# Split-weight passes on TensorE with their columns in descending order

**Profiler page.** The page is one execution under the profiler, slowest core; times in us unless marked ns, Lnnn a source line. Parts: engine busy times, 40 slices in busy tenths (PEclk is TensorE's granted clock), DMA queues, the critical chain, the costliest instruction groups (busy, mean ns, idle before and its releaser), DMA issues.

```text
span 3563.4 us, 49689 instructions
## 1 busy us (share of the span) xinstructions
PE 3435.1 (96%) x19988; PEld 2982.4 (84%) x19988; DVE 2382.9 (67%) x3005; ACT 993.5 (28%) x1716; POOL 2042.8 (57%) x1100
## 2 busy tenths in 40 slices
PE   7999899999999999999999999999999999999997
PEld 7899789999999879977778778878887875788886
DVE  6787898877833578888888863386336765743435
ACT  4406442312110241654232110111114444322201
POOL 4355334655766645533566766677665662466674
PEclk9999999999999999999999999999999999999998
DMA  3122111222323322211223432343335441223332
GB/s 137 60 89 78 48 48 66 83 89 96 126 89 100 111 68 89 81 55 56 83 86 106 147 127 101 100 147 127 100 104 203 142 154 52 91 94 100 101 106 71
DMA packets 96898, 348.29 MB, mean 98 GB/s; under 512 B 10848, under 2 KB 13152, under 8 KB 93664
## 3 DMA queue, kind: packets, MB, share of 16 engines
q1 hardware_dynamic: 80064, 289.44, 24.7%
q10 hardware_dynamic: 16672, 56.70, 4.2%
HBM read 322.32 MB, written 23.79 MB: 97 GB/s over the span
## 4 chain that ended last, share of the span: by engine, by line
PE 75%; DVE 18%; ACT 3%; issue 2%; DMA 1%; POOL 0%; ACTq 0%; DVEq 0%; POOLq 0%
PE acc L521 23%; PE acc L522 22%; PE acc L524 22%; DVE cu L2088 3%; PE acc L783 1%; PE aux L835 1%; DVE ptmp L2291 1%; PE acc L864 1%; PE aux L710 1%; DVE pap L2291 1%; DVE fpr L1821 1%; DVE mtmp L1875 1%; DVE pcp L2291 1%; PE aux L690 1%; PE aux L754 1%
## 5 line engine op out<-in xcount | busy, mean ns | idle before, releaser
L494 POOL TENSOR_SCALAR whi<-raw 128x1024 fp32r<-128x1024 f32 x548 | 624.9, 1140 | 1447.0 <-PE acc L524 1425.9
L496 POOL TENSOR_TENSOR wlo<-raw,whi 128x1024 fp32r<-128x1024 f32 x548 | 1418.0, 2588 | 45.7
L521 PE MATMUL acc<-nhi_s,whi 128*128 128x512 f32 x1568 | 619.8, 395 | 19.6 <-DVE fpr L1818 6.1
L524 PE MATMUL acc<-nhi_s,wlo 128*128 128x512 f32 x1568 | 612.0, 390 | 0.0
L522 PE MATMUL acc<-nlo_s,whi 128*128 128x512 f32 x1568 | 612.0, 390 | 0.0
L521 PE MATMUL acc<-bhi,whi 128*128 128x264 f32 (+1 forms) x1864 | 555.9, 314 | 12.3 <-ACT tqg L1149 5.5
L522 PE MATMUL acc<-blo,whi 128*128 128x264 f32 (+1 forms) x1864 | 542.0, 307 | 0.0
L524 PE MATMUL acc<-bhi,wlo 128*128 128x264 f32 (+1 forms) x1864 | 447.0, 306 | 0.0
L521 PEld LDWEIGHTS acc<-bhi,whi 128*128 128x128 f32 x1864 | 354.1, 190 | 43.4 <-issue 10.5
L521 PEld LDWEIGHTS acc<-nhi_s,whi 128*128 128x128 f32 x1568 | 295.3, 188 | 92.7 <-issue 13.5
L522 PEld LDWEIGHTS acc<-blo,whi 128*128 128x128 f32 x1864 | 353.8, 190 | 14.9
(11 more groups left out here) (410 smaller groups left out, 5865.1 us busy)
## 6 DMA issues: line engine op xcount, KB each, us to landing
raw<-in_w SPq DMA_DIRECT2D x548, 512.0 KB, 3.3
kept_cp<-pcp ACTq DMA_DIRECT2D x4, 1280.0 KB, 6.4
cp<-kept_cp ACTq DMA_DIRECT2D x4, 1280.0 KB, 10.2
kept_ap<-pap ACTq DMA_DIRECT2D x4, 1024.0 KB, 6.1
kept_cs<-pcs ACTq DMA_DIRECT2D x4, 1024.0 KB, 6.4
ap__151<-kept_ap ACTq DMA_DIRECT2D x4, 1024.0 KB, 6.9
cs__162<-kept_cs ACTq DMA_DIRECT2D x4, 1024.0 KB, 6.8
merge_gates<-gout ACTq DMA_DIRECT2D x16, 256.0 KB, 2.2
```

The costliest lines, as they stand in the source:

```text
L494: pool.tensor_scalar(hi, w, 1.0, 0.0, ALU.mult, ALU.add).then_inc(sem("w_hi"), 1)
L496: pool.tensor_tensor(lo, w, hi.bitcast(F32), ALU.subtract).then_inc(sem("w_split"), 1)
L521: pe.matmul(acc[s][:, f, 0:TH], hi, xh[:, f * TH:(f + 1) * TH], start=a, stop=False)
L524: m = pe.matmul(acc[s][:, f, 0:TH], lo, xh[:, f * TH:(f + 1) * TH], start=False, stop=z)
```

**Timings so far.**

- time, median of 3 runs: 3560.92 us (3560.88 to 3561.52)
- the profiled execution: its own time: 3565.33 us
- its span in the trace: 3563.4 us
- mean granted TensorE clock: 0.987
- TensorE busy (matmul): 3435.1 us, 96% of the span
- TensorE weight loads, beside the matmuls: 2982.4 us, 84%
- VectorE busy: 2382.9 us, 67%
- GpSimd busy: 2042.8 us, 57%
- ScalarE busy: 993.5 us, 28%

**Task.**

```python
proj = jnp.einsum("btd,de->bte", n, w_in[l])
...
a = jax.nn.silu(jnp.einsum("btd,df->btf", f, w_ffn_gate[l])) * jnp.einsum("btd,df->btf", f, w_ffn_up[l])
h = h + jnp.einsum("btf,fd->btd", a, w_ffn_down[l])
```

**Change tried.** Each of the three passes takes its moving columns through a view that runs from the last to the first, and writes the PSUM columns through such a view, in `products` and in `short`. Cuts, order of passes and stationary operands stay as they are.

```diff
                     for f in range(T // TH):
-                        pe.matmul(acc[s][:, f, 0:TH], hi, xh[:, f * TH:(f + 1) * TH], start=a, stop=False)
-                        pe.matmul(acc[s][:, f, 0:TH], hi, xl[:, f * TH:(f + 1) * TH], start=False, stop=False)
+                        pe.matmul(acc[s][:, f, 0:TH][:, ::-1], hi, xh[:, f * TH:(f + 1) * TH][:, ::-1], start=a, stop=False)
+                        pe.matmul(acc[s][:, f, 0:TH][:, ::-1], hi, xl[:, f * TH:(f + 1) * TH][:, ::-1], start=False, stop=False)
                     for f in range(T // TH):
-                        m = pe.matmul(acc[s][:, f, 0:TH], lo, xh[:, f * TH:(f + 1) * TH], start=False, stop=z)
+                        m = pe.matmul(acc[s][:, f, 0:TH][:, ::-1], lo, xh[:, f * TH:(f + 1) * TH][:, ::-1], start=False, stop=z)
...
-                    pe.matmul(bank(n), hi, xh, start=j == 0, stop=False)
-                    pe.matmul(bank(n), hi, xl, start=False, stop=False)
-                    m = pe.matmul(bank(n), lo, xh, start=False, stop=j == nk - 1)
+                    pe.matmul(bank(n)[:, ::-1], hi, xh[:, ::-1], start=j == 0, stop=False)
+                    pe.matmul(bank(n)[:, ::-1], hi, xl[:, ::-1], start=False, stop=False)
+                    m = pe.matmul(bank(n)[:, ::-1], lo, xh[:, ::-1], start=False, stop=j == nk - 1)
```

**Estimate beforehand.** The prediction took TensorE's three passes over the split weights, 67% of the span and paced by their columns, as the bound. At 0 ns for each pass the change summed to 0 us, giving 3561 us, within 3552 to 3585 us.

**After the run.** The kernel now needs 0.81% more time.

| | before | after |
|---|---|---|
| time, median | 3561.22 us (3560.88 to 3566.78, 4 runs) | 3591.53 us (3590.14 to 3592.05, 4 runs) |
| ratio, 95% interval | | 1.0081 (1.0063 to 1.0098) |
| span of the profiled execution | 3563.4 us | 3589.8 us |
| TensorE busy (matmul) | 3435.1 us | 3468.7 us |
| mean granted TensorE clock | 0.987 | 0.990 |

The change costs 30 us, 0.8%. The instructions, their order and the bytes moved are the same in both traces.

A forecast was written before the change was run, and what follows sets the result against it.

The forecast's parts named there:

- What bounds the kernel: TensorE, through its three passes over the split weights, was said to hold 67% of the span.
- three passes over split weights: On TensorE: hi times high part, hi times low part, lo times high part; 23%, 22% and 22% of the chain.
- What the change moves: In every pass of a sum, only column read and PSUM write order turn; no instruction, byte or wait added or removed.
- a backward read is free: In the split-weight passes, reading moving columns backward was taken to cost nothing, judged from the state product of L922.
- 0 ns for each pass: The forecast sum for the turned passes on TensorE: 0 ns each, 0 us in all.
- a product that already reads half of its columns backward: State product of L922: 110 ns over 31 steps, against 111 ns for the forward product of L937.
- this gap: The L922 evidence runs at two cycles a column; a backward read at one, and a backward write, are not shown.
- The named way to slower: Each pass start costs 14 of 227 ns more on 67% of the span: 147 us, about 3708 us; any slower 0.20.

**Why the prediction was wrong.**

**What bounds the kernel: right.** The prediction took TensorE's three passes over split weights as the bound, 67% of the chain. The whole change of time came from there: in a feed-forward with nothing else in the way 1584 passes of 512 columns took 370.70 instead of 360.39 us.

**What the change moves: right.** The prediction said that no instruction, byte or wait is added, and none was.

**The failed step: a backward read is free, "0 ns for each pass".** Main cause of the outcome: reading 512 moving columns from the last to the first lengthens the distance between two passes from 226.7 to 233.3 ns, 6.6 ns or 2.9%. With the read alone backward the kernel took 3588.7 us against 3563.2 us (ratio 1.0072, 1.0055 to 1.0088) and its passes were 233.3 ns apart; with the write alone backward it took 3561.91 us (ratio 0.9999, 0.9990 to 1.0009), and they were 226.7 ns apart.

The evidence for that step was a product that already reads half of its columns backward at no visible cost. It has 128 columns in plain fp32, and its records, forward and backward alike, start 111 to 112 ns apart at the full clock, two cycles a column. The prediction named this gap itself, and still forecast 0. The changed kernel shows how little such a witness says: at 264 columns the direction costs nothing either (a feed-forward of 387.0 instead of 388.0 us), and passes of 512 columns pay.

**The named way to slower was near in form and too large.** It let each start cost 14 ns more and applied that to 67% of the span, 147 us. Measured were at most 6.6 ns a pass, and in this kernel on passes of 512 columns alone. The trace before has these, by form: 1568 + 528 on each line, 344 that read `bhi` or `blo` and 64 + 64 + 32 + 16 smaller ones, three lines each, and 144 in `short`, some 7,990. At 6.5 ns they would cost 52 us; the spans of the two traces differ by 26.4 us, the medians by 30.3.

**Where the other half went.** Most of it is shown, in three parts.

- In the second and third feed-forward VectorE prepares tables while TensorE multiplies, and TensorE had waits to give there. Each of the two grew by 5.8 us instead of 10.3, so 9 us were absorbed, and TensorE's visible waits in this stretch fell from 9.9 to 3.8 us. In the third the granted clock was 0.995 before and 1.000 after, which can be up to 1.7 us of it.
- The second layer's 1032 passes over `bhi` and `blo` took 232.2 ns forward already and 233.9 backward, so they paid 1.8 ns and not 6.6: some 5 us less.
- Passes of 264 columns became slightly shorter. Their feed-forward took 388.04 us in the trace before and with the write alone backward, 386.97 in the trace after and 387.0 with the read alone backward, all at the full granted clock. That is 0.3 ns for each of 3168 passes, and some 3 us over the 9,600 of the kernel if it holds for all.

What is left lies mainly in the state space and neighbourhood attention. They grew by 1.9 us, where their roughly 1,200 passes of 512 columns would add 7. TensorE waits for other engines there, and the granted clock of the stretch was 0.978 before and 0.985 after; which of the two took up the cost isn't separated.

**A page's rule beside it.** The Trainium skill, "Advanced Engine Details and Errata", section PSUM Cachelines, says that any non-contiguous access pattern significantly slows matmuls. A pattern with step -1 writes neighbours in reverse, and the run with the write alone backward shows no cost, ratio 0.9999. The Trainium skill, same page, section SBUF Cachelines, asks for at least two accesses in a row to one line of 16 bytes. A backward read of 4-byte columns still has four, so by that rule it would be free; the run with the read alone backward measured 6.6 ns on a pass of 512 columns, and the measurement decides.

**What stays open.** Why a backward read costs 6.6 ns in some passes of 512 columns, 1.8 in others and nothing at 264. It isn't in proportion to the columns: with columns cut or left out so that widths from 128 to 512 followed one another, 21 passes cost 20 ns more backward and 24 passes 68 ns more, where proportion gives 79 and 140 ns. It isn't the last column of a bank either, since passes of columns 0 to 383 paid 2.9 ns each in the second of these. What varies is as much the forward pass: whole forward passes took 227 ns in the feed-forwards, 231 to 233 ns among other widths, and 232 ns over `bhi` and `blo`, in unbroken runs of up to 70 equal passes, while backward ones took 233 to 235 ns on average in all of these. So a part of what backward loses is an advantage that some forward passes have. Those over `bhi` and `blo` differ in where their columns lie (rows of 528, from column 16 on), and that this matters wasn't tried. Nor was it tried whether weight loads hide a cost at 264 columns: there they were busy 100% of a stretch, at 512 columns 83%. Runs of one width alone, both ways and at several places of the row, would tell.

**What to carry to other kernels.**

Turn the write of a sum rather than the read, where a reversed order is wanted: at 512 columns the reversed write was free and the reversed read cost 2.9% of the pass. Where passes follow one another without a gap, price a new access pattern by the distance between starts at the width and type at hand; a witness that runs at half the column rate says nothing of it. Read it for each operand, too: here the same width and direction cost 6.6 ns in one product and 1.8 in another. Multiply such a price only by the stretches in which nothing else is waited for: here about half of it reached the end.

**What the runs showed of the hardware.**

- A backward read of 512 moving fp32r columns: 233.3 instead of 226.7 ns from start to start in the feed-forwards, at the full granted clock; 233.9 instead of 232.2 ns where the columns lie in rows of 528, from column 16 on. At 264 columns it costs nothing (a feed-forward of 387.0 instead of 388.0 us).
- A backward write of the sum in PSUM: no difference (226.7 ns).
- Whole forward passes of 512 columns among passes of 384 and 496 columns took 231 ns, among their like in the feed-forwards 227 ns.
